# A decoder trunk with expert retrieval: the last search of the first pass split by heads, and the last projection chunk moved behind a turn's dots

### What does this kernel compute?

```python
D_MODEL, SEQ, DEPTH = 1024, 256, 2
PEER_HEADS, PEER_TOPK, N_KEYS = 8, 16, 128

def peer_chunk(xc, wq, keys, u_tab, v_tab):        # 128 tokens
    q = (xc @ wq).reshape(c, PEER_HEADS, 2, PEER_QDIM // 2)
    sc = jnp.einsum('thpd,hpkd->thpk', q, keys)
    top_v, top_i = lax.top_k(sc, PEER_TOPK)
    cand = (top_v[:, :, 0, :, None] + top_v[:, :, 1, None, :]).reshape(c, PEER_HEADS, -1)
    cand_id = (top_i[:, :, 0, :, None] * N_KEYS + top_i[:, :, 1, None, :]).reshape(c, PEER_HEADS, -1)
    best_v, best_pos = lax.top_k(cand, PEER_TOPK)
    ids = jnp.take_along_axis(cand_id, best_pos, axis=-1)
    gate = jax.nn.softmax(best_v, axis=-1)
    act = jax.nn.gelu(jnp.einsum('td,thkd->thk', xc, u_tab[ids])) * gate
    return jnp.einsum('thk,thkd->td', act, v_tab[ids])

for layer in range(DEPTH):
    z = rms_norm(x, norm_mix[layer]) @ w_in[layer]
    # four mixers on slices of z: forgetting attention, dilated attention,
    # differential attention, a diagonal state space model
    mixed = jnp.concatenate([fox_o, dil_o, diff_o, s5_o], axis=-1)
    x = x + mixed @ w_out[layer]
    x = x + peer(rms_norm(x, norm_ffn[layer]), peer_wq[layer], peer_keys[layer], peer_u[layer], peer_v[layer])
```

### What was edited?

In pass 0 the pairs and the numbers of the fourth quarter (heads 6 and 7) were done for both heads together, in turns 13 and 14. They are now four steps of one head each, in turns 14 to 17: pairs of head 6, pairs of head 7, numbers of head 6, numbers of head 7. What waits for the last numbers of pass 0 (the gathers of its fourth quarter, and the load of the output weights of pass 1) now waits for head 7. Second, for each of passes 1 to 3, `project 7` and `z` move from turn 5 to turn 6 of the pass before. There `project 7` stands ahead of the rows of v of turn 6, and the rest of the turn's steps behind them. Before, all steps of turn 6 stood ahead of its rows.

```diff
@@ -131,8 +131,8 @@
 
     project = [[f"project {k}", f"project {k + 1}"] for k in range(0, KC, 2)]
     start = [["rows 0", "square 0"], ["mean 0", "project 0", "project 1"], ["project 2"], ["project 3", "project 4"],
-             ["project 5"], ["row", "project 6", "project 7", "z"]]
-    middle = [["s5 in", "lam", "qk sums"],
+             ["project 5"], ["row", "project 6"]]
+    middle = [["project 7", "own rows", "z", "s5 in", "lam", "qk sums"],
               ["bu", "qk scale 0"],
               ["keys 0", "turn back 0"],
               ["logits 0", "softmax 0", "turn back 1"],
@@ -193,8 +193,8 @@
     inner = [["ids 5", "best 1"], ["rows 0", "best 2"], ["best 3"],
              ["project 0", "project 1", "project 2", "pairs 1", "ids 1"],
              ["project 3", "project 4", "project 5", "pairs 2"],
-             ["row", "project 6", "project 7", "ids 2", "z"]]
-    behind = {13: ["pairs 3"], 14: ["ids 3"]}
+             ["row", "project 6", "ids 2"]]
+    behind = {14: ["pairs 10"], 15: ["pairs 11"], 16: ["ids 10"], 17: ["ids 11"]}
     late = {18: ["steps 1", "phases 1"], 19: ["angles 0"], 20: ["angles 1", "angles 2"], 21: ["angles 3", "angles 4"],
             22: ["sines 1"], 23: ["tables 1"]}
     later = {1: ["blocks 1"], 6: ["turned 1"]}
@@ -223,13 +223,19 @@
                 plan.append(("rows of v", n, i))
             if i < len(own):
                 do(own[i], n)
-            if i < len(mixing):
-                do(mixing[i], n + 1)
+            steps = mixing[i] if i < len(mixing) else []
+            if "own rows" in steps:
+                cut = steps.index("own rows")
+                do(steps[:cut], n + 1)
+                plan.append(("rows of v", n, i))
+                do(steps[cut + 1:], n + 1)
+            else:
+                do(steps, n + 1)
             if n == 0:
                 do(behind.get(i, []), n)
             if n < NB:
                 do((late, later)[n].get(i, []), n)
-            if i:
+            if i and "own rows" not in steps:
                 plan.append(("rows of v", n, i))
     plan.append(("gathered", PASSES - 1, 0))
     return plan
@@ -423,6 +429,10 @@
 
             return {4: 1, 5: 2, 1: 3, 2: 4, 3: 5}[i] if n == 0 else 4 * n + i + 2
 
+        def found_ids(n, i):
+
+            return {4: 1, 5: 2, 1: 3, 2: 4, 10: 5, 11: 6}[i] if n == 0 else 4 * n + i + 3
+
         def added(m):
 
             return m // HALVES < PASSES - 1 and ADD_FIRST <= m % HALVES <= ADD_LAST
@@ -515,7 +525,7 @@
                         load_chunk(n, k)
                 sp.wait_ge(z_ps, 6 * n + 6 if n else 2)
                 if n == 1:
-                    sp.wait_ge(ids_ready, searched(0, 3))
+                    sp.wait_ge(ids_ready, found_ids(0, 11))
                 if n == NB:
                     sp.wait_ge(s5_bt_ps, 2)
                 wout_rows = w_out[layer].rearrange("(h k p) n -> h p k n", h=2, p=P)
@@ -649,7 +659,7 @@
                 if n == 0:
                     a.wait_ge(cst_rest, 16)
                 else:
-                    a.wait_ge(ids_ready, searched(n - 1, 2 if n == 1 else 3))
+                    a.wait_ge(ids_ready, found_ids(n - 1, 2 if n == 1 else 3))
                 u2 = T[:, 0:1024].rearrange("p (h j t) -> p h j t", h=2, j=4)
                 for j in range(4):
                     a.activation(u2[:, :, j, :], by(ps[:, 2, 0:256], P), ACT.Copy, scale=hm4[:, j:j + 1]).then_inc(um_ready, 1)
@@ -740,7 +750,7 @@
             def find_ids(n, i):
                 heads = heads_of(i)
                 part = gates[:, n % NB, TOPK * heads.start:TOPK * heads.stop]
-                a.wait_ge(best_sub, searched(n, i))
+                a.wait_ge(best_sub, found_ids(n, i))
                 a.wait_ge(rstd, norms(n, 1) + 1)
                 a.activation(part, part, ACT.Exp, scale=ffn_rstd[n % NB]).then_inc(gate_exp, 1)
 
@@ -1185,7 +1195,7 @@
             def pairs(n, i):
 
                 heads = heads_of(i)
-                h0 = 6 if (n, i) == (0, 3) else 0
+                h0 = 6 if n == 0 and i >= 10 else 0
                 top, best, pos, cand = (v16_kept, late_best, late_pos, late_cand) if h0 else found
                 two = [(k, cand[:, k - heads.start, :]) for k in range(heads.start, heads.stop)]
                 for k, c in two:
@@ -1211,11 +1221,12 @@
 
                 b, heads = n % NB, heads_of(i)
                 part, keys, count = slice(TOPK * heads.start, TOPK * heads.stop), slice(2 * heads.start, 2 * heads.stop), heads.stop - heads.start
-                late = (n, i) == (0, 3)
+                late = n == 0 and i >= 10
                 i16, i16f, pos, posd, posf, idf, hit, best = (i16_kept, late_i16f, late_pos, late_posd, late_posf, late_idf, late_hit, late_best) if late else decoded
-                own = slice(0, TOPK * count) if late else part
+                own = part
                 if late:
-                    heads, keys = slice(0, count), slice(0, 2 * count)
+                    heads, keys = slice(i - 10, i - 9), slice(2 * (i - 10), 2 * (i - 9))
+                    own = slice(TOPK * (i - 10), TOPK * (i - 9))
                 hits = hit[:, 0:count, :, :]
                 hit3 = hits.rearrange("p n k a -> p (n k) a")
                 g3 = by(gates[:, b, part], TOPK)
@@ -1238,11 +1249,11 @@
                 step(v.tensor_scalar(idf[0][:, own], idf[0][:, own], float(NE * (n // NB)), None, ALU.add))
                 rest = slice(8, TOPK) if i == 4 else part
                 v.tensor_copy(ids[:, b, rest], idf[0][:, own if late else rest]).then_inc(ids_ready, 1)
-                v.wait_ge(gate_exp, searched(n, i))
+                v.wait_ge(gate_exp, found_ids(n, i))
                 step(v.reduce_sum(small[:, 400:400 + count], g3, AX))
                 step(v.reciprocal(small[:, 400:400 + count], small[:, 400:400 + count]))
                 v.tensor_tensor(g3, g3, bc(small[:, 400:400 + count], 2, TOPK), ALU.mult).then_inc(gates_ready, 1)
-                v.wait_ge(gates_ready, searched(n, i))
+                v.wait_ge(gates_ready, found_ids(n, i))
 
             def take_dots(n, i):
                 m, g, b = HALVES * n + i, i % 2, n % NB
@@ -1661,11 +1672,12 @@
                         if i == 0:
                             gp.wait_ge(quick_ready, 1)
                         elif i == 2:
-                            gp.wait_ge(ids_ready, searched(0, 4))
+                            gp.wait_ge(ids_ready, found_ids(0, 4))
                         elif i == HALVES // 8:
-                            gp.wait_ge(ids_ready, searched(0, 5))
+                            gp.wait_ge(ids_ready, found_ids(0, 5))
                     elif i % (HALVES // 4) == 0:
-                        gp.wait_ge(ids_ready, searched(n, i // (HALVES // 4)))
+                        q = i // (HALVES // 4)
+                        gp.wait_ge(ids_ready, found_ids(n, 11 if (n, q) == (0, 3) else q))
                     for k in range(RING_G * i, RING_G * (i + 1)):
                         t = SLOTS * n + k
                         if t >= RING:
```

### Where does the old version spend its time?

One profiled execution on the slowest core, in us unless ns is written; L12 is line 12 of the kernel. 1 busy time (PEld: TensorE's weight loads), 2 busy tenths in 40 slices (PEclk: granted clock), 3 DMA queues, 4 the chain that ended last, 5 costly groups with the idle time before them and its releaser, 6 DMA issues.

```text
span 1602.7 us, 15154 instructions
## 1 busy us (share of the span) xinstructions
PE 1384.5 (86%) x4622; PEld 752.1 (47%) x4622; DVE 1171.1 (73%) x2830; ACT 455.1 (28%) x1094; POOL 592.6 (37%) x525
## 2 busy tenths in 40 slices
PE   7898999899886898898897799999888788777787
PEld 4667455454464444454366344555446433333333
DVE  5828999867778798784668888787567986764554
ACT  3532244342311224333121133334212222121112
POOL 1003346245333333453333434445442434333331
PEclk9999999899998899999998899999999889889999
DMA  9459999899999999999999999999999999999997
GB/s 357 159 194 384 397 386 422 350 396 420 416 412 421 400 423 369 418 421 418 422 413 414 423 421 415 421 390 394 420 417 412 420 395 421 422 421 421 422 421 310
DMA packets 103133, 632.07 MB, mean 394 GB/s; under 512 B 9697, under 2 KB 10977, under 8 KB 35214
## 3 DMA queue, kind: packets, MB, share of 16 engines
q0 software_dynamic: 74144, 537.97, 81.5%
q1 hardware_dynamic: 28910, 93.14, 15.0%
HBM read 630.01 MB, written 1.06 MB: 394 GB/s over the span
## 4 chain that ended last, share of the span: by engine, by line
PE 45%; DMA 30%; DVE 16%; issue 5%; ACT 2%; POOL 1%; another core or an unknown queue 0%; SPq 0%; DVEq 0%; ACTq 0%
PE ps L1627 26%; DMA ring<-table_uv,ids 25%; PE ps L1594 6%; DVE ring L1259 5%; PE ps L1407 5%; DMA W<-peer_wq 4%; PE ps L1572 2%; ACT diag L782 1%; ACT acts L759 1%; PE ps L1638 1%; POOL ring L1683 1%; PE ps L1392 1%; DVE W L1025 1%; PE ps L1474 1%; DMA W<-s_in 1%
## 5 line engine op out<-in xcount | busy, mean ns | idle before, releaser
L1627 PE MATMUL ps<-ring,diag 128*128 128x512 f32 x1884 | 899.3, 633 | 170.5 <-ACT diag L782 164.2
L1683 POOL DMA_INDIRECT ring<-table_uv,ids x512 | 587.1, 1147 | 972.2 <-PE ps L1627 832.1
L1627 PEld LDWEIGHTS ps<-ring,diag 128*128 128x128 f32 x1884 | 373.8, 203 | 646.0 <-issue 636.2
L1259 DVE CUSTOM_DVE_ANT_0 ring<-ring,h 128x1024 f32<-128x1024 f32 x384 | 456.2, 1223 | 149.7 <-DMA ring<-table_uv,ids 147.6
L759 ACT ACTIVATE acts<-dots,small 128x4 f32<-128x4 f32 x126 | 37.4, 297 | 887.9 <-DVE dots L1259 860.0
L1259 DVE CUSTOM_DVE_ANT_0 ring<-ring,ps 128x1024 f32<-128x1024 f32 x120 | 144.7, 1220 | 96.1 <-DMA ring<-table_uv,ids 95.7
L782 ACT ACTIVATE diag<-cst,weights 128x128 f32<-128x128 f32 x471 | 151.4, 390 | 28.9 <-DVE weights L1268 28.7
L1594 PE MATMUL ps<-hT,W 128*128 128x128 f32 x960 | 118.4, 287 | 22.4 <-DMA W<-peer_wq 22.4
L1594 PEld LDWEIGHTS ps<-hT,W 128*128 128x128 f32 x960 | 116.9, 204 | 26.8 <-issue 26.8
L1407 PE MATMUL ps<-W,hT 128*128 128x512 f32 (+2 forms) x256 | 95.2, 527 | 2.7 <-DVE hT L899 2.7
L1407 PEld LDWEIGHTS ps<-W,hT 128*128 128x128 f32 x256 | 48.5, 190 | 52.0 <-issue 47.4
(11 more groups left out here) (303 smaller groups left out, 1173.6 us busy)
## 6 DMA issues: line engine op xcount, KB each, us to landing
W<-peer_wq SPq DMA_DIRECT2D x13, 2048.0 KB, 29.8
W<-w_in SPq DMA_DIRECT2D x16, 1282.0 KB, 10.4
W<-w_out SPq DMA_DIRECT2D x8, 2048.0 KB, 18.7
ring<-table_uv,ids POOLq DMA_INDIRECT x512, 13.3
W<-w_in SPq DMA_DIRECT2D x8, 898.0 KB, 8.9
W<-w_in SPq DMA_DIRECT2D x4, 1024.0 KB, 12.0
ring<-w_in SPq DMA_DIRECT2D x2, 1544.0 KB, 18.7
ring<-w_in SPq DMA_DIRECT2D x2, 1536.0 KB, 21.2
```

The lines of the kernel that those rows point to most:

```text
L1259: v.tensor_tensor_reduce(ring_u[:, r, :], ring_u[:, r, :], tokens, 1.0, 0.0, ALU.mult, ALU.add, dots[:, s:s + 1]).then_inc(dots_done, 1)
L1627: mm = pe.matmul(ps[:, c, :], diag[:, s, :], ring_v[:, r, c * 512:(c + 1) * 512], start=(k == 0), stop=(k == SLOTS - 1), skip_group_check= ...
L1683: gp.indirect_dma_start(ring[:, t % RING, :], None, table_uv, bass.IndirectOffsetOnAxis(ap=ids[:, b, k:k + 1], axis=0)).then_inc(pair_in[t ...
```

### What were the times without the change?

| | us |
|---|---|
| time, median of 3 runs (1603.28 to 1610.44) | 1604.34 |
| span of the profiled execution | 1602.7 |
| TensorE busy | 1384.5 (86%) |
| VectorE busy | 1171.1 (73%) |
| ScalarE busy | 455.1 (28%) |
| GpSimd busy | 592.6 (37%) |

### What was predicted before the run?

Transfer engines were taken as the bound, so idle transfer time was summed: 3 to 4 us from the search, 1 to 2 us in each of two passes, nothing or 1 us lost in the last; 6 us off 1604.3, 1598.5 us, range 1590 to 1606.

### What happened to the run time?

The kernel needs nearly the same time, 0.41% more.

| | before | after |
|---|---|---|
| time, median (lowest to highest, 14 runs each) | 1604.3 us (1601.61 to 1610.44) | 1610.99 us (1607.93 to 1618.1) |
| ratio to before, 95% interval | | 1.0041 [1.003, 1.0052] |
| span of the profiled execution | 1602.7 us | 1609.9 us |
| TensorE busy | 1384.5 us | 1382.5 us |
| VectorE busy | 1171.1 us | 1172.7 us |

A forecast was written before the change was run, and what follows sets the result against it.

The forecast's parts named there:

- The first premise: From about 120 us on, transfer engines set the pace, share 1.00 or more in most stretches; time is won where they idle.
- The two stretches where the transfers stood idle before: From 300 us, shares 0.80 and 0.79, six microseconds lost in 30; near 597.30 us, share 0.76, 3.6 us lost.
- the 7: Idle transfer time at VectorE's search, 300 to 345 us, of which 3 to 4 us were counted as won.
- Net 1 to 2 us in each of two passes, nothing or a loss of 1 us in the last: Moving project 7 and z, rows ahead: four slots free 4.3 us sooner, against later transposes and output weights some 7 us later.
- 3 to 4 us of the 7: Search of the last two heads over four turns: TensorE gets rows sooner, splitting costs 2 to 3 us of small operations.
- The later output weights of the mixer block: First half, 2 MB or 5 us of transfer, waits for the last numbers, three turns later, and no longer fills the hole.
- The strongest way to the other side: Output weights queue before gate weights and gathers, TensorE waits in turns 19 to 21; with the transposes' wait, 1612 us.

### Why was the prediction wrong?

The forecast was 1598.5 us, 6 us faster, within half a per cent; the kernel took 1610.99 us, 7 us slower. It did end within half a per cent of before, the outcome that was given the best chance (0.54), but outside the range of 1590 to 1606 and on the other side, so that band was met by luck and not by the mechanism. Some terms, briefly: the transfer engines gather expert rows into a ring of slots; a turn is one round of the main loop, and its rows of v, on TensorE, free four slots; project 7 is the last chunk of the input projection, which the change moved from turn 5 to turn 6, ahead of that turn's rows, and with that it put the rows ahead of the turn's other steps.

**What held.** The first premise, that the transfer engines set the pace and that time is won and lost where they stand idle, held: 3.0 MB of missing transfers at 420 GB/s are 7.1 us, and the spans differ by 7.2. In the slowest kernel measured, with ScalarE's table loads moved behind a gelu, 5.2 MB are missing, 12.5 us, and the span is 12.4 us longer. The two stretches where the transfers stood idle before were named rightly. The one at 310 us (VectorE's search) went from 138 to 370 GB/s, the one at 600 us (the projection chunks) from 276 to 423. In the sum itself, the shares give six idle microseconds at 300 to 330 us, and it goes on with "the 7"; its terms add up to 6.0 us, so to 1598.3 and not 1598.5 us. Neither changes the outcome.

**The step that failed, and the main cause.** The forecast said of the moved projection chunk: "Net 1 to 2 us in each of two passes, nothing or a loss of 1 us in the last". It named that the transposes (0.38 us of TensorE, for the state space model) now stand behind the rows, but priced only TensorE's order and the later output weights, not ScalarE, which must work through its own list in order. In the kernel after, ScalarE stood idle for 6.84 us because its next item was the copy of these transposes, and then took from 231.39 to 238.94 us for the copies, four small steps and four table loads, with turn 7's gelu behind them. Before, this work began at 223.69 us. TensorE waited 1.66 and 3.16 us, no ring slot came free from 231 to 240 us, and the transfers fell to 171 GB/s from 240 to 250 us, 6.0 us of transfer lost against before. In the last of the three passes the same waits (1.66 and 3.17 us) stand at 1007 to 1016 us, with a stretch at 315 GB/s. In the middle one TensorE waited 6.47 us at 626 us, for another small copy of ScalarE, but there the net was a gain. With the moved projection alone, one execution of each kernel gives by its transfers, against before: 1.9 MB lost from 200 to 300 us (4.5 us at 420 GB/s), 1.1 MB won from 600 to 650 us (2.6 us), 1.1 MB lost from 1000 to 1060 us (2.7 us). This stands in place of the forecast's 1 to 2 us won, 1 to 2 us won, and nothing or 1 us lost. Shown by: with only the moved projection the kernel took 1614.16 us (ratio to before 1.005 [1.0033, 1.0066], with the whole change 1.0041 [1.003, 1.0052]); with only the search by heads 1603.88 us (0.9987 [0.9973, 1.0001]); and with the whole change but the rows of turn 6 put behind its steps again, so that ScalarE's work ran beside them, 1602.37 us (0.9977 [0.9965, 0.9989]), 8.6 us less than the change by the medians, 10 us by the ratios. Moving ScalarE's table loads behind the gelu instead moved the wait to VectorE (4.47 us) and then TensorE (5.43 us), and gave 1616.96 us. So the main cause of the loss is that rows stand ahead of the transposes and start ScalarE's chain seven microseconds too late. That the order of the rows costs it is shown by the run with them put behind; that ScalarE's chain is how it costs it is read from the traces, and no run shortened the chain with the rows left in front.

The Trainium skill, in "ScalarE: Activation LUTs", section "What ACT_TABLE_LOAD costs", gives a load of about 1283 ns and a drain of about 1380 ns behind it, 2.66 us for each switch. The trace has 1.28 us for each load, in agreement; but four loads with their small functions took 5.87 us (233.07 to 238.94 us), under 1.5 us for each, so the drain is not seen here.

**Search by heads: no gain that can be measured, two sizes off.** The forecast counted "3 to 4 us of the 7" won where VectorE's search of the last two heads was spread over four turns. This was too little for the hole itself: with this part alone, 310 to 320 us rose by 260 GB/s, 2.6 MB or 6.2 us. The later output weights of the mixer block, which wait for the end of the search, were counted in the sum only as work that no longer fills the hole. In fact they also held the gate weights behind them: issued 0.4 us after 2 MB, those took 24.1 us to land instead of 9.7, and TensorE waited 9.68 us with this part alone. Most of the gain went there and in the next stretches (364 and 360 GB/s at 380 to 400 us, before 420 and 423): of 2.8 MB won from 300 to 340 us, 2.0 MB were lost again by 420 us. The time was 1603.88 us, a ratio of 0.9987 [0.9973, 1.0001].

The Trainium skill, in "DMA: Bandwidth & Descriptors", section "Queues, rings and completion order", says that on each engine descriptors are taken in the order of their ring. The trace agrees: the 256 KB of gate weights took 9.4 us, not 24.1, when they were issued ahead of the 2 MB of output weights.

**The strongest way to the other side.** The forecast gave it as gate weights queued behind output weights, with the transposes' wait beside it, and 1612 us, with a chance of 0.10 for any loss over half a per cent. Both waits came, and the time was near that. But the order of weight was reversed: with the gate weights issued first the kernel took 1607.2 us, 3.8 us less than with the whole change, with the rows last 8.6 us less, and once the rows were last, removing the other gave nothing measurable. While TensorE waits, the transfers go on (411 GB/s at 370 to 380 us after), and what differs is the stretch behind it. Four traces have this wait. Where it took 9.66 us (the whole change) and 9.68 us (the search alone), 380 to 390 us fell to 302 and 364 GB/s; where it took 7.96 us (rows last) and 7.23 us (table loads behind the gelu), the same stretch stayed at 419 and 415. This fits a ring that has work for the shorter waits and not for the longer ones, but no run changed the length of this wait and nothing else, so why it costs one kernel some microseconds and another none stays open.

**Project 7 a turn later** filled its hole: at 600 to 610 us it turned 276 into 423 GB/s, 3.5 us of transfer, where 1 to 2 us were counted as the net. But that it gains time is not shown: with it and the rows last the ratio to before was 0.9977 [0.9965, 0.9989], and without it, with the search by heads alone, 0.9987 [0.9973, 1.0001], and these intervals overlap.

### What carries over to other kernels?

When one engine's work is put ahead of a small step that feeds another engine, follow that other engine's list to its end. The cost is not the small step but everything that stands in line behind it, here 7.5 us of copies and table loads ahead of the next gelu. And a load that is made to wait takes with it every load issued after it on its queue, so small urgent loads go ahead of large ones. Here that gave about 4 us while the rows stood in front, and nothing measurable once they stood last.

### What was not expected of the hardware?

During a wait of TensorE of nearly ten microseconds, with 1.86 us busy from 370 to 380 us, the transfers ran on at 411 GB/s, and they fell only in the next stretch, to 302. With the rows of turn 6 last, a wait of 7.96 us cost nothing that could be measured, with 419 GB/s behind it. And profiled executions of these kernels differ by up to 1.4 MB moved at 200 us, summed over stretches of 10 us, from stretches that no edit touches. So a difference of that size between two traces says something only where the wait that makes it stands beside it, or where it comes back in other kernels: the loss at 1020 to 1030 us (1.0 MB) is there in all three kernels that put the rows ahead and leave ScalarE's table loads in place (315, 352 and 317 GB/s), and in none of those with the rows last or with the search alone (424, 420 and 418).
